# Other PSUM banks for two transposes, and an earlier wait, in a mixture-of-experts loop

## The edit

The transposed tokens go to the U banks and the transposed activations to the R banks, the reverse of before. So the wait for all additions of the expert before (`acc_ready`) now stands ahead of `turn_act`, not behind it; two other waits go. VectorE makes the weighted picks (`wpicks`) ahead of the second half of the additions, not behind.

```diff
--- before.py
+++ after.py
@@ -796,7 +796,7 @@
 
                 pe.wait_ge(xtok_ready, turn + 1)
                 for c in range(8 // groups):
-                    last = nc.tensor.transpose(psum[:, R + c // 4, c % 4 * P:(c % 4 + 1) * P], xtok[:, c * P:(c + 1) * P], ident)
+                    last = nc.tensor.transpose(psum[:, U + c // 4, c % 4 * P:(c % 4 + 1) * P], xtok[:, c * P:(c + 1) * P], ident)
                 last.then_inc(xtr_ps, 1)
 
             def weights(j, turn):
@@ -830,10 +830,8 @@
 
             def turn_act(i, turn, groups):
                 pe.wait_ge(act_ready, turn * 2 + (i + 1))
-                if groups == 1:
-                    pe.wait_ge(lc_ready, turn * 2 + 2)
                 for c in range(4 // groups):
-                    last = nc.tensor.transpose(bank[U + i][:, c * P:(c + 1) * P], act[:, i, c * P:(c + 1) * P], ident)
+                    last = nc.tensor.transpose(bank[R + i][:, c * P:(c + 1) * P], act[:, i, c * P:(c + 1) * P], ident)
                 last.then_inc(atr_ps, 1)
 
             def down(i, turn, groups):
@@ -876,7 +874,6 @@
                 if not isinstance(turn, int):
                     pe.wait_ge(xg_ready, turn)
                     pe.wait_ge(spread_ready, turn)
-                    pe.wait_ge(acc_ready, turn * 8 + 1)
                 by_size(pe, n, b, lambda groups: (gather(turn, groups), turn_x(turn, groups)))
 
             def spread_out(i, turn, n, b):
@@ -906,8 +903,9 @@
                     if not isinstance(turn, int) or turn:
                         pe.wait_ge(spread_ready, turn)
                     by_size(pe, after, b, lambda groups: gather(turn + 1, groups))
+                pe.wait_ge(acc_ready, turn * 8 + 1)
+
                 by_size(pe, n, b, lambda groups: (turn_act(0, turn, groups), turn_act(1, turn, groups)))
-                pe.wait_ge(acc_ready, turn * 8 + 1)
                 if not ends:
                     by_size(pe, after, b, lambda groups: turn_x(turn + 1, groups))
                 by_size(pe, n, b, lambda groups: (down(0, turn, groups), down(1, turn, groups)))
@@ -1132,11 +1130,11 @@
 
                 act_.wait_ge(xtr_ps, turn + 1)
                 if groups == 1:
-                    last = copy(xg.rearrange("p (b c) n -> p b (c n)", b=2), psum[:, 4:6, :])
+                    last = copy(xg.rearrange("p (b c) n -> p b (c n)", b=2), psum[:, 2:4, :])
                 else:
                     m = CAP // groups
                     last = copy(xg[:, :, 0:m].rearrange("p (g c) n -> p c g n", g=groups),
-                                bank[4][:, 0:8 * m].rearrange("p (c g n) -> p c g n", g=groups, n=m))
+                                bank[2][:, 0:8 * m].rearrange("p (c g n) -> p c g n", g=groups, n=m))
                 last.then_inc(xg_ready, 1)
 
             def start(turn, e, b):
@@ -1155,7 +1153,7 @@
                     act_.wait_ge(atr_ps, turn * 2 + (i + 1))
 
                     o = actT[:, 4 * i:4 * i + 4, 0:m].rearrange("p (g c) n -> p c g n", g=groups)
-                    t_ = bank[2 + i][:, 0:CHC // groups].rearrange("p (c g n) -> p c g n", g=groups, n=m)
+                    t_ = bank[4 + i][:, 0:CHC // groups].rearrange("p (c g n) -> p c g n", g=groups, n=m)
                     if groups == 1:
                         o, t_ = o[:, :, 0, :], t_[:, :, 0, :]
                     elif groups == 4:
@@ -1509,10 +1507,9 @@
                     by_size(v, after, b, lambda groups: picks(turn + 1, e + 1, groups))
                 if not begins:
                     add(0, turn - 1)
-                by_size(v, n, b, lambda groups: glu(1, turn, groups))
+                by_size(v, n, b, lambda groups: (glu(1, turn, groups), wpicks(turn, e, groups)))
                 if not begins:
                     add(1, turn - 1)
-                by_size(v, n, b, lambda groups: wpicks(turn, e, groups))
                 v.wait_ge(dn_ps, turn * 2 + 2)
                 if not ends:
                     bias_rows(e + 1)
```

## The program it belongs to

```python
logits = h @ w_router + b_router
top_val, top_idx = top_k(logits, 4)          # 4 of 32 experts for each token
gates = softmax(top_val)
# for each expert e, on the rows xb = h[tok] routed to it:
gu = xb @ w_gu[e] + b_gu[e]                  # 1024 x 2048
x_glu, x_lin = split(gu, 2)
x_glu, x_lin = minimum(x_glu, 7), clip(x_lin, -7, 7)
act = x_glu * sigmoid(1.702 * x_glu) * (x_lin + 1)
out = (act @ w_down[e] + b_down[e]) * gate   # 1024 x 1024
acc = acc.at[tok].add(out)
```

## Where the time went without the edit

| | before |
|---|---|
| time, median of 3 runs | 1453.9 us (1451.09 to 1457.89) |
| the profiled execution's own time | 1457.89 us, span 1455.8 us |
| TensorE matmuls busy | 1243.7 us (85%) |
| VectorE busy | 378.1 us (26%) |
| ScalarE busy | 216.6 us (15%) |
| DMA | 454.63 MB, mean 312 GB/s |
| chain of waits | PE 63%, DMA 13%, SyncE's queue 13%, issue 4%, DVE 4%, ACT 2% |

### Its profile

How to read it: one execution, slowest core, us unless ns; L and a number is a source line. 1 busy time by engine, 2 the same in 40 slices (tenths; PEclk the granted TensorE clock), 3 DMA queues, 4 the chain that set the end, 5 groups by cost and what they waited for, 6 DMA issues and landing times.

```text
span 1455.8 us, 26717 instructions
## 1 busy us (share of the span) xinstructions
PE 1243.7 (85%) x10191; PEld 667.9 (46%) x10192; DVE 378.1 (26%) x1023; ACT 216.6 (15%) x482; POOL 29.3 (2%) x51
## 2 busy tenths in 40 slices
PE   3899989887776878789879998899999979878995
PEld 2677766663444333344534444444444433434442
DVE  1114535433122213112323113113222212321123
ACT  1323252122011001011101110110111101101010
POOL 0001110001000000000000000000000000000000
PEclk9899998896879889799989999999999989989997
DMA  9932237352999999998999979979999999999792
GB/s 358 364 129 82 62 127 246 117 194 72 377 370 387 387 387 387 387 387 303 356 387 387 382 260 383 387 248 386 387 387 387 387 387 387 387 387 376 278 370 74
DMA packets 230508, 454.63 MB, mean 312 GB/s; under 512 B 6941, under 2 KB 11677, under 8 KB 230429
## 3 DMA queue, kind: packets, MB, share of 16 engines
q1 hardware_dynamic: 222608, 448.02, 84.3%
q10 hardware_dynamic: 7852, 5.94, 1.3%
HBM read 450.77 MB, written 3.17 MB: 312 GB/s over the span
## 4 chain that ended last, share of the span: by engine, by line
PE 63%; DMA 13%; SPq 13%; issue 4%; DVE 4%; ACT 2%; DVEq 0%; ACTq 0%
PE psum L828 27%; PE psum L850 13%; SPq L469 13%; DMA ring<-w_gu 11%; PE psum L543 9%; PE psum L870 3%; PE psum L731 3%; PE psum L791 2%; DMA ring<-w_ada 2%; PE psum L512 1%; PE psum L799 1%; DVE work L1494 1%; PE psum L855 1%; DVE work L1478 1%; DMA work<-c0T 1%
## 5 line engine op out<-in xcount | busy, mean ns | idle before, releaser
L828 PE MATMUL psum<-ring,work 128*32 128x256 f32 (+2 forms) x3008 | 447.4, 507 | 104.2 <-DMA ring<-w_gu 77.3
L828 PEld LDWEIGHTS psum<-ring,work 128*32 128x32 f32 (+2 forms) x3008 | 188.1, 137 | 339.6 <-issue 279.5
L850 PE MATMUL psum<-ring,work 128*32 128x128 f32 (+2 forms) x2880 | 222.8, 332 | 14.1 <-issue 11.8
L850 PEld LDWEIGHTS psum<-ring,work 128*32 128x32 f32 (+2 forms) x2880 | 139.3, 126 | 89.0 <-issue 59.5
L1478 DVE TENSOR_SCALAR work<-psum 128x128 f32<-128x128 f32 (+2 forms) x64 | 25.3, 396 | 533.1 <-PE psum L828 533.1
L935 ACT ACTIVATE work<-psum 128x320 f32<-128x320 f32 (+4 forms) x238 | 92.9, 408 | 363.9 <-PE psum L850 240.0
L543 PE MATMUL psum<-h,ring 128*128 128x320 f32 x448 | 126.9, 441 | 1.2 <-ACT h L979 1.2
L1149 ACT ACTIVATE work<-work 128x128 f32<-128x128 f32 (+2 forms) x64 | 25.1, 393 | 629.5 <-DVE work L1478 629.5
L1494 DVE TENSOR_TENSOR work<-psum,work 128x320 f32<-128x320 f32 x256 | 107.8, 482 | 16.0 <-PE psum L870 14.0
L543 PEld LDWEIGHTS psum<-h,ring 128*128 128x128 f32 x448 | 85.9, 193 | 37.2 <-issue 3.4
L1468 DVE TENSOR_SCALAR work<-csb 32x128 f32<-32x128 f32 x32 | 8.8, 274 | 293.1 <-PE psum L850 292.2
(11 more groups left out here) (231 smaller groups left out, 703.7 us busy)
## 6 DMA issues: line engine op xcount, KB each, us to landing
ring<-w_gu SPq DMA_DIRECT2D x128, 2048.0 KB, 18.7
ring<-w_down SPq DMA_DIRECT2D x64, 2048.0 KB, 19.5
ring<-w_ada SPq DMA_DIRECT2D x12, 2048.0 KB, 10.1
ring<-w_in SPq DMA_DIRECT2D x7, 2048.0 KB, 21.0
ring<-w_out SPq DMA_DIRECT2D x2, 2048.0 KB, 8.6
x<-xT ACTq DMA_DIRECT2D x1, 1280.0 KB, 13.5
yT<-h SPq DMA_DIRECT2D x4, 320.0 KB, 2.2
csb<-const ACTq DMA_DIRECT2D x1, 784.0 KB, 8.6
```

What stands on the lines that cost most here:

```text
L828: last = mm(o.rearrange("p (s n) -> p s n", s=2), l, r, start=kk == 0, stop=kk == KD)
L850: last = mm(bank[DN + i][m * g:m * (g + 1), 0:n], l, r, start=kk == 0, stop=kk == 8)
```

## Timing with the edit

Change in run time: +1.6%.

The changed kernel takes 1477.35 us (median, 1476.53 to 1483.42) against 1454.44 us, 1.65% slower: ratio 1.0165, 95% interval 1.0142 to 1.0186. Measured again in other rounds, the pair gave 1475.04 against 1455.83 us, ratio 1.0139 (1.0117 to 1.0161). The prediction had the direction, and a time 10 us too low.

The account below looks back on a forecast made before the run. Loads bound small experts, TensorE those over 64 tokens. Large experts 9.6 us, the last about 1.7 and middle-sized about 2 sum to +13 us: 1467 us, 8 times in 10 between 1458 and 1477.

Parts of the forecast that it names:

- the wait would move onto the path of the down product: All transposes of an expert, activations included, now wait for VectorE's additions, so the down product starts later.
- Its price in an expert over 64 tokens: In the groups 1 expert near 850 us, the down product starts near 854.6 instead of 852.2, about 2.4 us later.
- not 0.65: Release from the additions' end near 852.1 to the activation transposes' start near 852.75: 0.65 us, the same as before.
- The step that failed: Four experts over 64 tokens, all on the chain, each delay the down product 2.4 us: 9.6 us together.
- Middle-sized experts: Experts whose loads have little slack were to lose about 2 us together.
- the stretch of 1000 to 1100 us that was read as small experts: Loads bound the kernel here: the DMA moves 387 GB/s without a gap.
- The tail: The last expert, with nothing to load behind it, should lose about 1.7 us.
- Small experts: Where loads bound, the delay should hide behind the loads; no loss was priced.
- The way to no change: Queued loads cover the delay even around large experts; only the tail pays, about 1456 us; chance of within 0.5%: 0.19.

## Looking back

### Why the prediction got the direction and missed the size

The main cause of the slower time: TensorE now waits for VectorE's additions ahead of both transposes, and the additions come behind the picks. So the down product of an expert begins later, the ring's slots come free later, and the loads, which set the pace, stand longer: in the four experts over 64 tokens they fell from between 315 and 329 GB/s to between 278 and 311, where full stretches have 387. With the wait alone moved the kernel took 1470.96 us against 1457.43 (ratio 1.0077), with the picks alone moved 1467.37 (1.0069), and with the banks exchanged and the wait moved but the picks left, 1470.54, so the banks themselves cost nothing that was measured. Both parts together make the 1.4 to 1.65% of the change. A second, smaller cause is the granted clock, which falls where TensorE stands in the new wait.

- That the wait would move onto the path of the down product was right. Its price in an expert over 64 tokens came out by luck: the down product was forecast 2.4 us later and began 2.52 us later in the one that was priced, at about 850 us (5.12 us behind the activation in place of 2.60), 9.9 us later over the four such experts, forecast 9.6. But the additions let TensorE go after 0.28 us, not 0.65, and the slower transposes made up for it. At full clock, with unread products run in the wait, the down product began only 1.9 us later.
- The step that failed is the one that held every matmul behind the wait at its old duration, and took 4 x 2.4 = 9.6 us as all that these experts lose. They took 13.6 us longer, and the loads stood 14.3 us more in them. TensorE stood 2.94 to 3.65 us in place of 1.5, and behind that its granted clock was 0.57 for 4 us in the expert that was priced: transposes of 1.09 us took 1.79, and the down products of three of the four took 0.6 to 1.1 us longer (17.2 in place of 16.3, for one). In the fourth the down product had already been slow before (17.99 us); there TensorE waited 5.19 us for the first weights in place of 3.79, ahead of anything that the change touches.
- Middle-sized experts were priced at 2 us together. Five of them in a row, which hold most of the stretch of 1000 to 1100 us that was read as small experts, took 174.92 us in place of 160.49, with their down products 1.4 to 1.7 us later each, 7.6 us, and four of the five slower by 1.0 to 1.7 us, 5.2 us. That they have little slack was right, and so was that most of it is given back: the five experts behind took 11.8 us less. What stayed was the 4.1 us in which the loads ran dry, twice the forecast.
- The tail was forecast at 1.7 us and grew by 1.4. Small experts did hide their delay behind the loads, as forecast.
- The way to no change, queued loads that cover the delay even around the large experts, did not come about: just there the loads dropped.

How much of the time the lower clock costs is settled in part. With unread products run in the wait, so that TensorE stood far less in experts over 32 tokens, the five middle experts took 167.32 us in place of 174.92. The four large ones, from the end of the activation to the end of the down product, took 77.3 us together before, 89.1 and 88.4 in two profiles of the changed kernel, and 86.1 and 83.2 in two with such products. In the last, at a clock of 1.00 throughout, each took 1.9 us more than one at full clock before, in the changed kernel 3.1 to 3.8 more: there half of the loss or a little more is the wait, the rest goes with the clock. Much of the gain in the middle experts is given back anyway (the five experts behind them took 151.4 us with unread products, 146.7 in the changed kernel): the whole kernel was only 4 us shorter on one chip (1470.99 against 1475.04, intervals that overlap). It was still 15 us slower than the kernel before (1455.83), though the granted clock of its experts' stage, 0.95, was no lower than the 0.94 of before. So most of the loss comes without a lower clock; what the unread products cost by themselves is not measured apart.

Open is the difference between 17.8 us of the profiled pair and the 19.2 and 22.9 us of the medians: the first pick transposes came at 376 to 387 us in eight profiles, though nearly all the work ahead of them is the same, so the pairs of times carry more than the change. Part of that goes with the clock: among 26 executions of the kernel before on one chip, the shortest has 1451.59 us at a mean granted clock of 0.930, the longest 1462.76 at 0.914.

### What to carry to other kernels

When a wait moves ahead of TensorE's work, price the later start and then the speed of what follows: standing of 2 to 4 us here was followed by transposes or products near half clock. Where loads through a ring set the pace, take the time in which the loads stand (length times one less rate over full rate) from the trace, expert by expert: a delay of TensorE counted there, and was mostly given back elsewhere. The sum over the whole only repeats the growth of the time; the places are what it tells. A buffer that another engine frees late belongs to the work that is needed late: here the transposed tokens, needed only by the next expert, not the activations, needed at once.

### What was not expected of the hardware

Waits of nearly the same length are followed by either clock. In the five middle experts in a row of the changed kernel TensorE stood 1.13, 1.14 and 1.13 us in three successive ones; the down products behind took 9.63, 8.43 and 9.68 us. One of the slow ones, the timeline, and then a window with the granted clock 0.59:

```profile
1071.50 0.65 PE L834 MATMUL psum<-csb,work 128*128 128x128 f32 x4 [1.13 <-DVE work L1492]
1072.36 1.08 PE L799 MATMUL psum<-csb,h 128*128 128x128 f32 x4 [0.20 <-issue]
1073.37 4.88 PE L848 MATMUL psum<-ring,work 128*64 128x256 f32 x32
```

```profile
1073.40:1076.40 3.00, 3.00 (x19) 1.75 (x20) 0.00 (x0) 0.60 (x1) 0.00 (x0) 0.59 1.06 388
```

The first transposes behind the wait ran at full speed (0.65 us) and only the next, after 0.20 us more, slowed. Two kernels with the same waits, one with the wait alone moved and one with the banks exchanged as well, had down products of 260.0 and 247.8 us in all behind the first expert, and spans of 1470.6 and 1462.0 us, with medians only 0.4 us apart: a single profile of such a kernel holds several us of chance.
